# Expert weights streamed by halves of the contraction, and the expert loop reordered to match

**Trace summary.** How to read it: one execution, slowest core, us unless ns; L and a number is a source line. 1 busy time by engine, 2 the same in 40 slices (tenths; PEclk the granted TensorE clock), 3 DMA queues, 4 the chain that set the end, 5 groups by cost and what they waited for, 6 DMA issues and landing times. The chain is left out here.

```text
span 2257.6 us, 24717 instructions
## 1 busy us (share of the span) xinstructions
PE 2028.4 (90%) x9272; PEld 1309.3 (58%) x9272; DVE 1502.4 (67%) x1650; ACT 1052.0 (47%) x1005; POOL 484.5 (21%) x198
## 2 busy tenths in 40 slices
PE   6999998794799999999949997998849999999997
PEld 4777654574455555555527775665635555555554
DVE  4646265526688888888844434463378888888886
ACT  3431232301566666766632222341136666666664
POOL 1000010100143342433322201000012424334241
PEclk9999966895899999999979996588859999999999
DMA  5222300015599999999931224121429999999994
GB/s 163 75 75 78 112 1 12 14 63 189 209 363 378 365 372 371 366 378 365 365 118 38 75 75 143 45 66 39 186 83 341 368 370 368 374 369 370 370 369 156
DMA packets 250551, 487.46 MB, mean 216 GB/s; under 512 B 17492, under 2 KB 26196, under 8 KB 250488
## 3 DMA queue, kind: packets, MB, share of 16 engines
q1 hardware_dynamic: 228000, 444.76, 55.0%
q0 software_dynamic: 7168, 17.32, 3.5%
q10 hardware_dynamic: 15320, 24.53, 3.1%
HBM read 467.59 MB, written 17.30 MB: 215 GB/s over the span
## 5 line engine op out<-in xcount | busy, mean ns | idle before, releaser
L624 DVE TENSOR_TENSOR ring_r<-ring,arena_r 128x4096 fp32r<-128x4096 f32 x192 | 848.6, 4420 | 118.5 <-ACT arena_r L619 116.8
L147 PE MATMUL bank<-arena_r 128*66 128x512 f32 x3072 | 758.2, 396 | 2.9 <-DVE arena_r L638 2.9
L619 ACT ACTIVATE arena_r<-ring 128x4096 fp32r<-128x4096 f32 x192 | 692.4, 3624 | 131.9 <-PE bank L147 118.5
L147 PEld LDWEIGHTS bank<-arena_r 128*66 128x66 f32 x3072 | 414.6, 137 | 277.7 <-issue 4.9
L147 PE MATMUL bank<-ring_r,arena_r 128*66 128x512 f32 (+2 forms) x2024 | 518.5, 397 | 16.0 <-DVEq L124 10.8
L147 PEld LDWEIGHTS bank<-ring_r,arena_r 128*66 128x66 f32 (+2 forms) x2024 | 291.9, 145 | 197.4 <-DVEq L124 11.3
L147 PE MATMUL bank<-ring_r 128*128 128x512 f32 x896 | 216.9, 393 | 0.0
L147 PEld LDWEIGHTS bank<-ring_r 128*128 128x128 f32 x896 | 166.0, 188 | 35.4
L729 POOL DMA_INDIRECT h_mid<-arena,small x16 | 79.5, 4970 | 351.1 <-DVE arena L710 351.1
L729 POOL DMA_INDIRECT out_h<-arena,small x16 | 75.6, 4723 | 355.8 <-DVE arena L710 355.8
L717 POOL DMA_INDIRECT arena<-h_normed,small x32 | 135.1, 4221 | 28.9 <-POOL small L714 27.9
(11 more groups left out here) (277 smaller groups left out, 1918.6 us busy)
## 6 DMA issues: line engine op xcount, KB each, us to landing
ring<-in_expert_w_gate SPq DMA_DIRECT2D x64, 2048.0 KB, 13.4
ring<-in_expert_w_up SPq DMA_DIRECT2D x64, 2048.0 KB, 14.1
ring<-in_expert_w_down SPq DMA_DIRECT2D x64, 2048.0 KB, 11.1
ring<-in_even_w_in SPq DMA_DIRECT2D x8, 2048.0 KB, 9.2
ring<-in_odd_w_in SPq DMA_DIRECT2D x6, 2048.0 KB, 8.6
uT<-in_rpb_tiles ACTq DMA_DIRECT2D x16, 512.0 KB, 3.9
ring<-in_even_w_out SPq DMA_DIRECT2D x2, 2048.0 KB, 8.3
arena<-h_mid ACTq DMA_DIRECT2D x8, 512.0 KB, 5.3
```

Source lines behind the costliest of these rows:

```text
L147: ins = pe.matmul(ps, high(still[a_](k)), high(moving[b_](k)), start=start and first, stop=stop and last)
L619: act.activation(high(self.wh[self.HIGH_OF[j]]), ring[:, s], ACT.Copy).then_inc(self.w_hi, 1)
L624: dve.tensor_tensor(high(ring[:, s]), ring[:, s], part(self.wh[self.HIGH_OF[j]]), ALU.subtract).then_inc(self.w_lo, 1)
```

**Old kernel.**

- median of 3 runs: 2249.07 us (2224.0 to 2257.28)
- the profiled execution: its span: 2257.6 us
- PE busy: 2028.4 us (90%)
- DVE busy: 1502.4 us (67%)
- ACT busy: 1052.0 us (47%)
- 192 low parts (L624, DVE): 848.6 us, 4420 ns each
- 192 high parts (L619, ACT): 692.4 us, 3624 ns each
- DMA queue of the weights (q1): 228000 packets, 444.76 MB

**Reference program.**

```python
cap = EC_CAPACITY_FACTOR * seq_len // N_EXPERTS            # 2 * 528 // 16 = 66
aff = softmax(u @ w_router); gate, idx = top_k(swapaxes(aff, 1, 2), cap)
xs = u[bidx, idx]
hdn = silu(einsum('becd,edf->becf', xs, w_gate)) * einsum('becd,edf->becf', xs, w_up)
ys = einsum('becf,efd->becd', hdn, w_down) * gate[..., None]
return zeros_like(u).at[bidx, idx].add(ys)
```

**Patch.** A unit is now a half of the contraction (512 rows of the matrix, all 1024 columns), and partition p holds the four adjacent rows 4p to 4p+3 of that half, 16 KB in one piece. Gathered tokens and hidden values are turned from columns with a stride of 4, and the gain of the norm is loaded a second time in that layout (`gcol` grows to 8 rows). Each unit then adds to both column halves, so both banks of a product stay open over two units. The bodies of the loop on TensorE, ScalarE and VectorE are ordered anew: hidden values are made when the first half of the columns of unit 3 is ready, the output rows are evicted by ScalarE and no longer by VectorE, and the high and low parts stand in another order among the rest.

```diff
+        def full_rows(x):
+
+            return x.rearrange("p k c -> p (k c)").rearrange("p (k c) -> p k c", c=D)
+
         def stream_moe(sp, layer):
             names = ["expert_w_gate", "expert_w_up", "expert_w_gate", "expert_w_up", "expert_w_down", "expert_w_down"]
-            half = [0, 0, 1, 1, 0, 1]
+            rows = [0, 0, 1, 1, 0, 1]
             with sp.Fori(0, NE) as e:
                 for j in range(MOE_UNITS):
                     s = moe_slots[layer][j]
-                    w = a[names[j]][layer].rearrange("e (k p) c -> e p k c", p=128)
+                    w = a[names[j]][layer].rearrange("e (r p k) c -> e r p (k c)", p=128, k=4)
                     sp.wait_ge(ring_used[s], e + moe_base[layer][1][s])
-                    sp.dma_start(ring[:, s], w[bass.ds(e, 1), :, :, BLK * half[j]:BLK * (half[j] + 1)]
-                                 .rearrange("e p k c -> p (e k) c")).then_inc(ring_in[s], 16)
+                    sp.dma_start(ring[:, s].rearrange("p k c -> p (k c)"), w[bass.ds(e, 1), rows[j]]
+                                 .rearrange("e p x -> p (e x)")).then_inc(ring_in[s], 16)
...
                 pe.wait_ge(self.gathered, self.nth(e, 16, 16))
                 self.freed(pe, self.xT_in, e, 2, half)
                 for k in range(4):
-                    c = 128 * (4 * half + k)
-                    ins = pe.transpose(bank[7][:, k * CAP:(k + 1) * CAP], self.xs[:, c:c + 128], ident[0:CAP, 0:CAP])
+                    ins = pe.transpose(bank[7][:, k * CAP:(k + 1) * CAP], self.xs[:, BLK * half + k:BLK * half + BLK:4],
+                                       ident[0:CAP, 0:CAP])
                 ins.then_inc(self.xs_turned, 1)
 
             def nth(self, e, per_expert, i):
...
                 return e * per_expert + (self.l * NE * per_expert + i)
 
             def pe_body(self, pe, e, last):
-                def weights(j):
-                    s, _, _ = self.units(j)
-                    return (lambda k: self.wh[self.HIGH_OF[j]][:, k]), (lambda k: ring[:, s, k])
-
                 x = (lambda k: self.xTh[:, k]), (lambda k: self.xT[:, k])
                 hid = (lambda k: self.hTh[:, k]), (lambda k: self.hTl[:, k])
 
-                def product(b, lhs, j, ks=range(KB)):
-
+                def weights(j, part_, half):
+                    s, _, _ = self.units(j)
+                    w = full_rows(self.wh[self.HIGH_OF[j]] if part_ == 0 else ring[:, s])
+                    return lambda k: w[:, k, BLK * half:BLK * half + BLK]
+
+                def run(banks, lhs, j, rows, terms, halves_, ks=range(4)):
+
+                    for half in halves_:
+                        for a_, b_ in terms:
+                            w = weights(j, b_, half)
+                            for k in ks:
+                                ins = pe.matmul(bank[banks[half]][0:CAP, :], high(lhs[a_](4 * rows + k)), high(w(k)),
+                                                start=(rows == 0 and (a_, b_, k) == (0, 0, 0)),
+                                                stop=(rows == 1 and (a_, b_, k) == (0, 1, 3)))
+                    return ins
+
+                def whole(j):
                     pe.wait_ge(self.w_hi, self.nth(e, MOE_UNITS, j + 1))
-                    low = lambda: pe.wait_ge(self.w_lo, self.nth(e, MOE_UNITS, j + 1))
-                    return product3(pe, bank[b][0:CAP, :], lhs, weights(j), ks, ks[0] == 0, ks[-1] == KB - 1,
-                                    order=((0, 0), (1, 0), (0, 1)), before_last=low)
+
+                def rest(j):
+                    pe.wait_ge(self.w_lo, self.nth(e, MOE_UNITS, j + 1))
 
                 def used(j):
                     return ring_used[self.units(j)[0]]
...
                     self.freed(pe, self.h_lo, e, 2, half)
                     for k in range(4):
                         ins = pe.transpose(bank[6][:, k * CAP:(k + 1) * CAP],
-                                           self.hid[:, half * BLK + 128 * k:half * BLK + 128 * k + 128],
+                                           self.hid[:, half * BLK + k:half * BLK + BLK:4],
                                            ident[0:CAP, 0:CAP])
                     ins.then_inc(self.h_turned, 1)
 
+                HIGHS, LOWS = ((0, 0), (1, 0)), ((0, 1),)
+                GATE, UP, DOWN = (0, 2), (1, 3), (4, 5)
+
+                pe.wait_ge(self.x_lo, self.nth(e, 2, 1))
+                self.freed(pe, self.hidden[0], e, 1)
+                self.freed(pe, self.hidden[1], e, 1)
+                whole(0)
+                run(GATE, x, 0, 0, HIGHS, (0, 1))
+                rest(0)
+                run(GATE, x, 0, 0, LOWS, (0, 1)).then_inc(used(0), 1)
+                whole(1)
+                run(UP, x, 1, 0, HIGHS, (0, 1))
+                rest(1)
+                run(UP, x, 1, 0, LOWS, (0, 1)).then_inc(used(1), 1)
+
                 pe.wait_ge(self.x_lo, self.nth(e, 2, 2))
-                self.freed(pe, self.hidden[0], e, 1)
-                product(0, x, 0).then_inc(used(0), 1)
-                product(1, x, 1).then_inc(used(1), 1)
-                self.freed(pe, self.hidden[1], e, 1)
-                product(2, x, 2).then_inc(used(2), 1)
+                whole(2)
+                run(GATE, x, 2, 1, HIGHS, (0, 1))
+                rest(2)
+                run(GATE, x, 2, 1, LOWS, (0, 1)).then_inc(used(2), 1)
+                whole(3)
+                run(UP, x, 3, 1, HIGHS, (0,))
+                rest(3)
+                run(UP, x, 3, 1, LOWS, (0,)).then_inc(self.up_first, 1)
+                run(UP, x, 3, 1, HIGHS, (1,))
                 turn_hidden(0)
-                product(3, x, 3).then_inc(used(3), 1)
-                pe.wait_ge(self.h_lo, self.nth(e, 2, 1))
+                run(UP, x, 3, 1, LOWS, (1,)).then_inc(used(3), 1)
+
+                pe.wait_ge(self.h_hi, self.nth(e, 2, 1))
                 self.freed(pe, self.y, e, 2)
-                product(4, hid, 4, range(4))
+                whole(4)
+                run(DOWN, hid, 4, 0, ((0, 0),), (0, 1))
                 turn_hidden(1)
                 if not last:
                     self.turn_xs(pe, e + 1, 0)
-                product(5, hid, 5, range(4))
+                pe.wait_ge(self.h_lo, self.nth(e, 2, 1))
+                run(DOWN, hid, 4, 0, ((1, 0),), (0, 1))
+                rest(4)
+                run(DOWN, hid, 4, 0, LOWS, (0, 1)).then_inc(used(4), 1)
+                whole(5)
+                pe.wait_ge(self.h_lo, self.nth(e, 2, 2))
+                run(DOWN, hid, 5, 1, HIGHS, (0,))
                 if not last:
                     self.turn_xs(pe, e + 1, 1)
-                pe.wait_ge(self.h_lo, self.nth(e, 2, 2))
-                product(4, hid, 4, range(4, KB)).then_inc(used(4), 1)
-                product(5, hid, 5, range(4, KB)).then_inc(used(5), 1)
+                rest(5)
+                run(DOWN, hid, 5, 1, LOWS, (0,)).then_inc(self.down_first, 1)
+                run(DOWN, hid, 5, 1, HIGHS + LOWS, (1,)).then_inc(used(5), 1)
 
             def high_part(self, act, e, j):
                 s, fills, _ = self.units(j)
...
 
             def act_body(self, act, e, last):
                 def silu(half):
-                    s, _, n = self.units(2 * half)
+                    s, _, n = self.units(2)
                     act.wait_ge(ring_used[s], e + n + 1)
                     self.freed(act, self.hidden[half], e, 1)
                     act.activation(self.sg[:, half * BLK:half * BLK + BLK], bank[2 * half][0:CAP, :],
...
                                    bank[6][:, 0:4 * CAP].rearrange("p (k c) -> p k c", k=4),
                                    ACT.Copy).then_inc(self.h_hi, 1)
 
+                def out_rows(half):
+                    if half:
+                        s, _, n = self.units(5)
+                        act.wait_ge(ring_used[s], e + n + 1)
+                    else:
+                        act.wait_ge(self.down_first, self.nth(e, 1, 1))
+                        self.freed(act, self.scattered, e, 16)
+                    act.sem_inc(self.y_due, 1)
+                    act.activation(self.y_sb[:, half * BLK:half * BLK + BLK], bank[4 + half][0:CAP, :], ACT.Copy,
+                                   scale=self.gate[:, bass.ds(e, 1)]).then_inc(self.y, 1)
+
                 self.high_part(act, e, 2)
-                silu(0)
                 self.high_part(act, e, 3)
                 self.high_part(act, e, 4)
+                silu(0)
                 silu(1)
                 hidden_high(0)
                 self.high_part(act, e, 5)
-                if not last:
-                    self.high_part(act, e + 1, 0)
                 hidden_high(1)
                 if not last:
                     self.x_high(act, e + 1, [0])
+                    self.high_part(act, e + 1, 0)
+                    self.x_high(act, e + 1, [1])
+                out_rows(0)
+                out_rows(1)
+                if not last:
                     self.high_part(act, e + 1, 1)
-                    self.x_high(act, e + 1, [1])
 
```

(36 more changed lines are left out.)

**After the run.** Run time went up by 9.7%.

The changed kernel takes 2449.68 us (median of 4 runs, 2447.01 to 2453.89) where the kernel before takes 2252.21 us (median of 4, 2224.0 to 2257.28). The ratio is 1.0973, with a 95% interval of 1.0907 to 1.1039: slower by about 197 us.

What follows compares the result with a forecast made beforehand. The prediction took a serial ring of ScalarE and VectorE in the expert loops as the bound: 30 turns, each 7.8 us longer, give 234 us, with hand-overs and tails 241; 2249 + 241 = 2490 us, range 2445 to 2550.

Steps and rivals of the forecast that it cites:

- TensorE sets the pace before: Expert loops before the change: TensorE busy 389.31 of 400 us at full clock, waiting only for hidden values, some 0.9 us per expert.
- The ring takes 43.1 us: Expert loop after the change: one serial turn of ScalarE and VectorE takes 43.1 us, 7.8 more than before; 30 turns, 234 us.
- The 7 us that I added for hand-overs and for the ends of the two loops: Hand-overs and the two loop tails: some microseconds on top of the 234 us of the turns, making 241 us.
- The sum of the terms: Whole kernel: 234 us for 30 longer turns and some microseconds for hand-overs and tails, 241 us added to 2249.
- the turn before the change: Expert loop before the change: one expert takes 35.3 us, from 68 low parts in 400 us, six per expert.
- The members of the ring are those named: Expert loop: the ring includes high parts 5, 0, 1, all low parts, second token copy behind low part 0, and two ScalarE evictions.
- Larger pieces save nothing: Weight transfers: DMA engines are full but no engine's rows show a wait for them, so larger pieces should save nothing.
- Making the hidden values earlier is worth at most 29 us: TensorE's hidden waits: the new schedule saves at most 0.9 x 32 = 29 us; with slack in the ring, 2220 us.
- The reserve for a lower clock: TensorE: longer gaps could lower its granted clock, which widens the range upward; no separate size given.

**Why the prediction was right.**

**The main cause.** The new order of the bodies makes one serial ring of ScalarE and VectorE that is longer than TensorE's work: first hidden values and their transposes, high part 5 on ScalarE, low part 5 on VectorE, first token copy and its rounding, high part 0 of the next expert, low part 0, second token copy and its rounding, two output evictions on ScalarE, high part 1, low parts 1 to 4. (High part: ScalarE rounds one of the six units of weights; low part: VectorE subtracts it from the unit; token copy: VectorE takes half of the gathered, transposed tokens of the next expert out of TensorE's bank.) A turn of the loop takes 42.05 us in place of 35.43, and 30 turns x 6.62 = 199 us, of 197 measured. With ScalarE alone reordered, so that the high parts of units 0 and 1 of the next expert come early, and all else of the change kept, the kernel took 2257.4 us beside 2257.86 us of the kernel before, where the changed one takes 2449.68 us.

**"TensorE sets the pace before" held.** In the kernel before it was busy 97% of the loop at full clock and waited only for the hidden values, 0.97 us a turn. In the changed kernel it waits for high parts: 33.9 us in 400 us.

**"The ring takes 43.1 us" held, 1.1 us too long.** I summed the whole durations of its members. In the trace an instruction of VectorE starts about 0.09 us before the listed end of the one ahead of it: low parts follow each other every 4.34 us, not every 4.42, and the first hidden values with transposes and hand-over took 1.46 us, not 1.68. The 7 us that I added for hand-overs and for the ends of the two loops were not there either: from the last expert's first hidden values to the end of the kernel the trace has 24.7 us, in place of 31.1 before. The sum of the terms was 241 us, and 197 were measured; 2490 was forecast, and 2449.68 lies near the low end of my range of 2445 to 2550. The mis-sized terms are the ring (30 x 1.08 = 32 us), the 7 us, and the turn before the change, which is 35.43 us and not 35.3 (30 x 0.13 = 4 us).

**The members of the ring are those named.** The ring had the second token copy behind low part 0, and the two evictions ahead of high part 1. With the second token copy put ahead of low part 0, so that high part 1 no longer waits for a low part, a turn fell to 38.06 us and the kernel to 2319.3 us. With the two output evictions back on VectorE, which has 4.2 us of idle time there, a turn fell by 1.14 us, the time that they held ScalarE, and the kernel to 2418.4 us, though VectorE had more to do. An idle engine is no proof of slack: VectorE was busy 71% of the stretch from 700 to 1100 us in the changed kernel, and still set its time with ScalarE.

**"Larger pieces save nothing" held.** With 4 KB pieces in place of 16 KB, no stride, and the order as changed, the kernel took 2436.67 us, 13 us less and not more. The units of weights landed 13.4, 14.1 and 11.1 us after their issue (gate, up and down matrix) before, and after 8.4, 7.8 and 7.8 us in the changed kernel, but no engine had waited for them in the loop, and the demand was lower, too (312 in place of 370 GB/s); with 4 KB pieces in the same order it was 8.0, 7.7 and 7.6 us. With both high parts early, where TensorE sets the pace, small pieces were again no loss: 34.93 us a turn, against 35.83 with large ones and strides.

**"Making the hidden values earlier is worth at most 29 us" was right as a bound, and the change as made shows none of it in the time.** With both high parts early and the rest as changed, TensorE's wait for the hidden values (0.97 us a turn before) was gone, but a turn took 35.83 us. The strided transposes (weight loads of 211 in place of 142 ns, about 0.7 us a turn) and a wait for the gathered tokens (0.6 us a turn) took it back. I had given both no price. With the stride and the large pieces taken out as well, a turn took 34.93 us, 0.50 less than before the change; there TensorE waited 0.6 us a turn for the first token copy (7.1 us in 400), which it had not done before. For the stride, the Trainium skill has a possible mechanism: "SBUF — State Buffer", in the section on the DMA port swizzle, says that consecutive accesses within a 16-byte line run at full rate, while each that crosses to a new line pays. A stride of four float32 crosses at every element, and the 69 ns more in each load agree with that. The same passage counts a stride of 4 float32 as still free, and there the measurement decides: it was not. No other stride was tried, so that the lines are the reason is not shown.

**The reserve for a lower clock was not needed.** In the same stretch the granted clock fell to 0.94, between full speed (2.4 GHz) and the lower level (1.2 GHz). Of TensorE's work only the transposes of the hidden values lie on the ring; its matmuls, which the lower clock lengthened, do not. That such a fall costs no time shows with the evictions back on VectorE: the first layer's loop ran at a granted clock of 1.00 and the second's at 0.96, and a turn took 40.91 and 40.98 us; the same 0.07 us lie between the layers of the kernel with the second token copy ahead, where the clock was 1.00 in both loops.

**What to carry to other kernels.**

Where two engines hand work to and fro in a loop, write down the order of both and follow one turn of the ring through it, with start-to-start times. The loop takes the longest ring, and a share of 60 or 70% on each engine says nothing against it. Put work that needs no result of the other engine (here the high parts of the next expert) ahead of work that waits for one. Larger DMA pieces are worth their price only where some wait ends on a landing, and here the price was in the consumers: look at the weight loads of strided transposes.

**What the runs showed of the hardware that was not expected.**

**TensorE after a gap.** In the changed kernel TensorE waits 3.41 us for high part 1, and the next 16 matmuls take 5.49 us, in place of 3.87 us at full clock:

```profile
917.27 5.49 PE L584 MATMUL bank<-arena_r 128*66 128x512 f32 x16 [3.41 <-ACT arena_r L661]
922.60 2.00 PE L584 MATMUL bank<-ring_r,arena_r 128*66 128x512 f32 x8
924.43 3.87 PE L584 MATMUL bank<-arena_r 128*66 128x512 f32 x16
```

For some 3 us of them the granted clock (third number from the end) is at its lower level, 0.50, before and after that it is 1.00:

```profile
917.30:918.10 0.80, 0.80 (x4) 0.51 (x5) 0.80 (x1) 0.80 (x1) 0.80 (x1) 1.00 1.04 430
918.20:921.40 3.20, 3.20 (x9) 1.63 (x8) 3.20 (x1) 3.20 (x2) 0.00 (x0) 0.50 0.97 342
921.60:924.60 3.00, 3.00 (x14) 1.78 (x13) 3.00 (x2) 3.00 (x2) 1.01 (x1) 1.00 0.48 130
```

With the second token copy ahead, the waits for high parts were at most 0.9 us, and the granted clock stayed at 1.00 in the stretch from 700 to 1100 us. With the evictions on VectorE they were up to 2.3 us a turn in both layers, and the granted clock was 1.00 in the loop of the first and 0.96 in that of the second. So the wait alone does not say whether the clock falls.

**GpSimd's DMA issues wait for VectorE.** Nothing of the change is on GpSimd, but the issue of a gather took 983 ns in the changed kernel (median) and 4416 ns before, and that of a scatter 1506 ns in place of 4936 to 4958. In the changed kernel the issue of the scatter falls into VectorE's idle time of 4.22 us (913.03 to 917.25), and that of the gather begins just before its end:

```profile
914.60 1.50 POOL L781 DMA_INDIRECT h_mid<-arena,small  x1 [30.76 <-ACT arena L704]
915.60 0.70 POOL L766 COPY small<-small 66x1 uint32 x1
917.19 0.98 POOL L769 DMA_INDIRECT arena<-h_normed,small  x1 [0.89 <-POOL small L766]
```

With both high parts early, VectorE is busy with low parts at that point, and they take 4.15 and 4.26 us:

```profile
901.41 4.15 POOL L780 DMA_INDIRECT h_mid<-arena,small  x1 [20.41 <-ACT arena L704]
905.06 3.50 POOL L765 COPY small<-small 66x1 uint32 x1
909.46 4.26 POOL L768 DMA_INDIRECT arena<-h_normed,small  x1 [0.89 <-POOL small L765]
```

The low part of VectorE that is under way when this gather is issued ends at 912.86, and the issue ends 0.86 us behind it, at 913.72: about as long as a whole issue takes in idle time (983 ns). In the kernel before it is 0.86 us as well (912.16 and 913.02). With the evictions on VectorE both cases stand in one kernel: the scatter's issue begins in idle time and takes 1.5 us, the gather's meets a low part and takes 4.26 us. The Trainium skill, "SBUF — State Buffer", in the section on the two separate sides, says that the port pair which VectorE and GpSimd share is an exclusive lock: a VectorE instruction with two SBUF inputs, such as the low part, and a GpSimd instruction that reads SBUF do not run together, and the one that comes second waits for the other's end. The spans agree, though spans of GpSimd are rough. So the issue of the gather takes longer when VectorE's idle time is removed.
